# Expert chunks queued between modulation pieces, and modulation products in four column quarters

## The diff under test

The load order interleaves pieces and expert chunks. In layer 0, four pieces come first, then four expert chunks, two pieces, six chunks, two pieces; in layer 1, the last two pieces of set 2 come behind six expert chunks and two pieces of set 1 behind eight, and two more pieces of set 1 move behind the layer's last chunk. `place_chunks` orders the buffers so that pieces take the raw buffers and the first expert chunks the borrowed ones. Each modulation product becomes four, of 32 output rows and 128 columns each, in column quarters of TensorE; the diagonal is picked with one multiplication and one reduction. Some products and sums of the second routing stage stand later, one product is moved into `enter`, and TensorE's expert stage no longer waits for the end of routing on the other engines.

```diff
 def load_list(k):
     late = [(s, n) for s in range(2) for n in range(ADA_PARTS)]
-    follow = {0: late[0:8]}
+    follow = {0: late[0:4], k.MOE0[0] + 3: late[4:6], k.MOE0[0] + 9: late[6:8]}
     follow[k.FIRST[("latent",)] + 1] = late[8:14]
-    follow[k.FIRST[("attout",)] + 3] = [(2, n) for n in range(ADA_PARTS)] + late[14:18]
-    follow[k.MOE0[1] + MOE_CHUNKS - 1] = late[18:24]
+    follow[k.FIRST[("attout",)] + 3] = [(2, n) for n in range(ADA_PARTS - 2)]
+    follow[k.MOE0[1] + 5] = [(2, n) for n in range(ADA_PARTS - 2, ADA_PARTS)]
+    follow[k.MOE0[1] + 7] = late[14:16]
+    follow[k.MOE0[1] + MOE_CHUNKS - 1] = late[16:24]
...
-                    raw_age[r], raw_holds[r] = n - 2 + (w_age[w] + SPLIT_SLOTS) / (n + SPLIT_SLOTS + 1), w_holds[w]
+                    raw_age[r], raw_holds[r] = -2 + (w_age[w] + SPLIT_SLOTS) / (n + SPLIT_SLOTS + 1), w_holds[w]
             for r in range(RAW_IN_W, MOE_RAWS):
-                raw_age[r], raw_holds[r] = n - 1 + (r - RAW_IN_W + 1) / 8, after_route(L, r)
+                raw_holds[r] = after_route(L, r)
+                raw_age[r] = (n + 2 * MOE_RAWS if raw_holds[r][0][0] == "route done" else -1) + (r - RAW_IN_W + 1) / 8
...
-        raw_age[r], raw_holds[r] = n, [("raw free", c)]
+        raw_age[r], raw_holds[r] = n if L is None else n + 4 * MOE_RAWS, [("raw free", c)]
...
 def route_tensor(k, pe, L, T):
...
     logits_tensor(k, pe, name, T - 1)
-    ada_rows(k, pe, L, 1, 7)
+    if L == 0:
+        ada_rows(k, pe, 0, 1, 7)
...
     mm.then_inc(*k.T.step("ranked", L))
     if L == 0:
-        ada_rows(k, pe, 0, 2, 2)
+        ada_rows(k, pe, 0, 2, 7, ADA_HALF)
     if L:
-        for n in range(ADA_PARTS):
-            ada_sums(k, pe, 2, n, 6)
-        pe.wait_ge(*k.after("modulation", 2))
+        ada_rows(k, pe, 1, 1, 7)
     pe.wait_ge(*k.after("places", L))
...
     if L:
-        pe.wait_ge(*k.after("ada picked", 1, 1))
-        ada_rows(k, pe, 1, 2, 7)
+        for n in range(ADA_PARTS - 2):
+            ada_sums(k, pe, 2, n, 7)
+        ada_sums(k, pe, 2, ADA_PARTS - 1, 7)
...
-def ada_rows(k, pe, s, g, bank, pieces=None):
-
-    for n in pieces or (2 * g, 2 * g + 1):
+def ada_rows(k, pe, s, g, bank, at=0):
+
+    for n in (2 * g, 2 * g + 1):
         pe.wait_ge(*k.after("raw", (s, n)))
         w = k.RAW[k.RAW_AT[(s, n)]]
         for i in range(4):
             f = 4 * (n % 2) + i
-            mm = pe.matmul(k.PS[:, bank, :], k.CS[:, f:f + 1].to_broadcast([P, P]), w[:, i * ADA_COLS:(i + 1) * ADA_COLS],
-                           start=(f == 0), stop=(f == DK - 1))
+            moving = w[:, i * ADA_COLS:(i + 1) * ADA_COLS].rearrange("p (a q c) -> p q a c", q=ADA_SIDES, c=ADA_SIDE)
+            for q in range(ADA_SIDES):
+                side = slice(q * ADA_SIDE, (q + 1) * ADA_SIDE)
+                mm = pe.matmul(k.PS[side, bank, at:at + 4 * ADA_SIDE].rearrange("p (a c) -> p a c", a=4),
+                               k.CS[:, f:f + 1].to_broadcast([P, ADA_SIDE]), moving[:, q, :, :], start=(f == 0), stop=(f == DK - 1))
...
 def enter_tensor(k, pe):
+    ada_rows(k, pe, 1, 2, 3, ADA_HALF)
     ada_rows(k, pe, 1, 3, 3)
...
-UNBARRED = [("tensor", "even_in"), ("tensor", "mlp"), ("tensor", "fox_in")]
+UNBARRED = [("tensor", "moe"), ("tensor", "even_in"), ("tensor", "mlp"), ("tensor", "fox_in")]
```

More of the change, by code:

```diff
@@ L165 @@
 ADA_COLS = 2 * 3 * D // ADA_PARTS
+ADA_SIDE = 32
+ADA_SIDES = P // ADA_SIDE
+ADA_HALF = 4 * ADA_SIDE
 def load_list(k):
     late = [(s, n) for s in range(2) for n in range(ADA_PARTS)]
-    follow = {0: late[0:8]}
+    follow = {0: late[0:4], k.MOE0[0] + 3: late[4:6], k.MOE0[0] + 9: late[6:8]}
     follow[k.FIRST[("latent",)] + 1] = late[8:14]
-    follow[k.FIRST[("attout",)] + 3] = [(2, n) for n in range(ADA_PARTS)] + late[14:18]
-    follow[k.MOE0[1] + MOE_CHUNKS - 1] = late[18:24]
+    follow[k.FIRST[("attout",)] + 3] = [(2, n) for n in range(ADA_PARTS - 2)]
+    follow[k.MOE0[1] + 5] = [(2, n) for n in range(ADA_PARTS - 2, ADA_PARTS)]
+    follow[k.MOE0[1] + 7] = late[14:16]
+    follow[k.MOE0[1] + MOE_CHUNKS - 1] = late[16:24]
     for n in range(ADA_PARTS):
@@ L215, in place_chunks @@
                     r = RAW_SLOTS + 2 * w + i
-                    raw_age[r], raw_holds[r] = n - 2 + (w_age[w] + SPLIT_SLOTS) / (n + SPLIT_SLOTS + 1), w_holds[w]
+                    raw_age[r], raw_holds[r] = -2 + (w_age[w] + SPLIT_SLOTS) / (n + SPLIT_SLOTS + 1), w_holds[w]
             for r in range(RAW_IN_W, MOE_RAWS):
-                raw_age[r], raw_holds[r] = n - 1 + (r - RAW_IN_W + 1) / 8, after_route(L, r)
+                raw_holds[r] = after_route(L, r)
+                raw_age[r] = (n + 2 * MOE_RAWS if raw_holds[r][0][0] == "route done" else -1) + (r - RAW_IN_W + 1) / 8
         r = min((s for s in raw_age if L is not None or s < RAW_SLOTS), key=lambda s: raw_age[s])
         k.RAW_AT[c], k.RAW_AFTER[c] = r, raw_holds.get(r, [])
-        raw_age[r], raw_holds[r] = n, [("raw free", c)]
+        raw_age[r], raw_holds[r] = n if L is None else n + 4 * MOE_RAWS, [("raw free", c)]
         if L is not None:
             if c == k.MOE0[L] + MOE_CHUNKS - 1:
+                raw_age = {s: age - 4 * MOE_RAWS for s, age in raw_age.items()}
                 for w in range(SPLIT_SLOTS):
@@ L484, in pool_vector @@
     V = k.V
+    dve.tensor_reduce(k.SIDE[:, :], const(k, "ident").rearrange("p (q c) -> p c q", q=ADA_SIDES), AX.X, ALU.add).then_inc(*V.step())
     bands_vector(k, dve)
@@ L662, in route_vector @@
     if L:
-        ada_piece(k, dve, 2, ADA_PARTS - 2)
-        ada_piece(k, dve, 2, ADA_PARTS - 1)
+        ada_piece(k, dve, 2, ADA_PARTS - 4)
+        ada_piece(k, dve, 2, ADA_PARTS - 3)
     if L == 0:
@@ L715, in route_vector @@
             *V.step())
-    else:
-        ada_pick(k, dve, 1, 1, 7)
     hits, sel = k.HITS[:, :, 0:T, :], k.CHOSE[:, :, 0:T, :]
@@ L770, in route_vector @@
                       place.unsqueeze(2).to_broadcast([P, 2 * T, P]), ALU.is_equal).then_inc(*V.step("places", L))
-    if L:
-        ada_done(k, dve, 2)
     dve.wait_ge(*k.after("table made", L))
@@ L788, in route_vector @@
     dve.tensor_scalar(k.BEI[0:1, 0:OVER], k.BE[0:1, :], float(3 * NE * L), None, ALU.add).then_inc(*V.step("experts", L))
-    if L:
-        ada_pick(k, dve, 1, 2, 7)
     dve.wait_ge(*k.after("group exp", L))
@@ L802, in route_vector @@
         ada_pick(k, dve, 0, 1, 7)
-        ada_pick(k, dve, 0, 2, 2)
+        ada_pick(k, dve, 0, 2, 7, ADA_HALF)
         ada_pick(k, dve, 0, 3, 3)
+    else:
+        ada_piece(k, dve, 2, ADA_PARTS - 2)
+        ada_piece(k, dve, 2, ADA_PARTS - 1)
+        ada_done(k, dve, 2)
+        ada_pick(k, dve, 1, 1, 7)
 def store_rows(k, pool, L, T):
@@ L1645, in attout_vector @@
         if half:
-            for n in range(6, ADA_PARTS - 2):
+            for n in range(6, ADA_PARTS - 4):
                 ada_piece(k, dve, 2, n)
@@ L1687, in ada_rows, with ada_pick @@
             f = 4 * (n % 2) + i
-            mm = pe.matmul(k.PS[:, bank, :], k.CS[:, f:f + 1].to_broadcast([P, P]), w[:, i * ADA_COLS:(i + 1) * ADA_COLS],
-                           start=(f == 0), stop=(f == DK - 1))
+            moving = w[:, i * ADA_COLS:(i + 1) * ADA_COLS].rearrange("p (a q c) -> p q a c", q=ADA_SIDES, c=ADA_SIDE)
[3 more added lines that the diff above has]
+                               k.CS[:, f:f + 1].to_broadcast([P, ADA_SIDE]), moving[:, q, :, :], start=(f == 0), stop=(f == DK - 1))
         mm.then_inc(*k.T.step("raw free", (s, n)))
     k.T.mark("ada rows", s, g)
-def ada_pick(k, dve, s, g, bank):
+def ada_pick(k, dve, s, g, bank, at=0):
     dve.wait_ge(*k.after("ada rows", s, g))
     dve.wait_ge(*k.V.now())
[L1698 to L1702, removed]
+    rows = k.PS[:, bank, at:at + 4 * ADA_SIDE].rearrange("p (a c) -> p a c", a=4)
+    dve.tensor_tensor(rows, rows, k.SIDE[:, :].unsqueeze(1).to_broadcast([P, 4, ADA_SIDE]), ALU.mult).then_inc(*k.V.step())
+    dve.wait_ge(*k.V.now())
+    dve.tensor_reduce(k.MODC[:, s, 4 * g:4 * g + 4], rows, AX.X, ALU.add).then_inc(*k.V.step("ada picked", s, g))
 def ada_total(k, s, n):
@@ L1734, in ada_sums @@
     for i in range(4):
-        at = 4 * (n // 2) + i
+        at = (HALF - 3 * DK if s == 2 else 0) + 4 * (n // 2) + i
         mm = pe.matmul(k.PS[:, bank, at:at + 1], ada_total(k, s, n)[:, i * P:(i + 1) * P], const(k, "ones")[:, 0:1], start=True, stop=True)
@@ L1748, in ada_done @@
         dve.wait_ge(*k.after("ada sums", s, ADA_PARTS - 1))
-        src = k.PS[:, 6 if s == 2 else 3, 0:3 * DK]
+        src = k.PS[:, 7, HALF - 3 * DK:HALF] if s == 2 else k.PS[:, 3, 0:3 * DK]
         dve.tensor_copy(k.MODC[:, s, 2 * DK:3 * DK], src[:, 2 * DK:3 * DK]).then_inc(*k.V.step())
@@ L1927, in enter_vector @@
     spread_vector(k, dve, 0, 1, k.UTE)
+    dve.wait_ge(*k.after("ada rows", 1, 3))
+    ada_pick(k, dve, 1, 2, 3, ADA_HALF)
     ada_pick(k, dve, 1, 3, 3)
@@ L3390, in program @@
     k.AID = k.at("assignments", [P, 4 * (XT + 1)], k.end, I32)
+    k.SIDE = k.at("side_ident", [P, ADA_SIDE], k.end)
```

## The computation

```python
def ada_mod(c, w, b):                      # four of these, w is 1024 x 3072
    m = (jax.nn.silu(c) @ w + b)[:, None, :]
    shift, scale, gate = jnp.split(m, 3, axis=-1)
    return shift, scale, 1.0 + gate
...
    def expert_block(args):                # w_gate, w_up: 1024 x 256, w_down: 256 x 1024
        e, xb = args
        return (jax.nn.silu(xb @ w_gate[e]) * (xb @ w_up[e])) @ w_down[e]
```

## Baseline

| what | value |
|---|---|
| median of 3 runs | 2548.28 us (2539.88 to 2549.58) |
| the profiled execution | 2534.56 us, span 2532.5 us |
| TensorE busy | 2309.3 us, 91% of the span |
| VectorE busy | 1246.9 us, 49% |
| ScalarE busy | 781.9 us, 31% |
| chain that ended last: TensorE | 74% |
| chain that ended last: VectorE, DMA | 16%, 4% |
| granted TensorE clock, mean | 0.951 of full |

### Profiler output for the unedited kernel

How to read it: one execution, slowest core, us unless ns; L and a number is a source line. 1 busy time by engine, 2 the same in 40 slices (tenths; PEclk the granted TensorE clock), 3 DMA queues, 4 the chain that set the end, 5 groups by cost and what they waited for, 6 DMA issues and landing times.

```text
span 2532.5 us, 27589 instructions
## 1 busy us (share of the span) xinstructions
PE 2309.3 (91%) x10608; PEld 1586.9 (63%) x10608; DVE 1246.9 (49%) x1906; ACT 781.9 (31%) x1367; POOL 125.7 (5%) x154
## 2 busy tenths in 40 slices
PE   6899997998889999799788999998987888999997
PEld 4533333876744333377567888876666776788886
DVE  5411114556731111578456555558747845633455
ACT  4211113455211111453124232233316642422321
POOL 1111110000001111100000000000000000000000
PEclk9999998999889999899779999999989999999999
DMA  5799996220679998532013443322100031322320
GB/s 204 264 394 401 388 363 234 92 67 1 227 304 399 385 390 335 197 116 94 23 50 108 150 150 127 123 100 84 67 17 1 1 133 67 104 87 100 117 75 34
DMA packets 90850, 416.19 MB, mean 164 GB/s; under 512 B 16600, under 2 KB 16960, under 8 KB 51408
## 3 DMA queue, kind: packets, MB, share of 16 engines
q1 hardware_dynamic: 71024, 373.26, 38.7%
q0 software_dynamic: 19696, 41.17, 4.5%
HBM read 516.34 MB, written 31.98 MB: 217 GB/s over the span
## 4 chain that ended last, share of the span: by engine, by line
PE 74%; DVE 16%; DMA 4%; ACT 3%; issue 2%; SPq 0%; POOL 0%; DVEq 0%; ACTq 0%; POOLq 0%
PE psum L109 15%; PE psum L110 15%; PE psum L111 14%; PE psum L868 13%; PE psum L891 6%; PE psum L1688 2%; DVE w_low L309 2%; PE psum L858 2%; DMA raw_in_x<-in_moe 1%; DMA raw<-in_ada 1%; DVE w_low L1032 1%; DVE ada_sums L1723 1%; ACT w_high L285 1%; DVE gla_head L2361 1%; DMA rows<-in_rows 1%
## 5 line engine op out<-in xcount | busy, mean ns | idle before, releaser
L309 DVE TENSOR_TENSOR w_low<-raw,w_high 128x2048 fp32r<-128x2048 f32 (+2 forms) x110 | 245.5, 2238 | 249.6 <-ACT w_high L285 235.5
L109 PE MATMUL psum<-x_high,w_high 128*128 128x512 f32 x848 | 348.1, 410 | 16.7 <-DVE x_low L1032 9.8
L110 PE MATMUL psum<-x_high,w_low 128*128 128x512 f32 x848 | 339.3, 400 | 0.0
L111 PE MATMUL psum<-x_low,w_high 128*128 128x512 f32 x848 | 337.3, 398 | 0.0
L285 ACT ACTIVATE w_high<-raw 128x2048 fp32r<-128x2048 f32 (+2 forms) x110 | 204.7, 1870 | 297.7 <-PE psum L111 280.5
L111 PE MATMUL psum<-w_low,mlp_high 128*128 128x512 f32 x512 | 202.2, 395 | 0.0
L110 PE MATMUL psum<-w_high,mlp_low 128*128 128x512 f32 x512 | 201.5, 393 | 0.0
L109 PE MATMUL psum<-w_high,mlp_high 128*128 128x512 f32 x512 | 200.5, 392 | 0.9 <-DVE mlp_low L1032 0.9
L109 PEld LDWEIGHTS psum<-x_high,w_high 128*128 128x128 f32 x848 | 160.5, 189 | 64.1 <-ACT u_tile L1818 6.9
L110 PEld LDWEIGHTS psum<-x_high,w_low 128*128 128x128 f32 x848 | 160.2, 189 | 43.8 <-issue 6.3
L111 PEld LDWEIGHTS psum<-x_low,w_high 128*128 128x128 f32 x848 | 160.4, 189 | 39.1 <-issue 0.6
(11 more groups left out here) (552 smaller groups left out, 4120.0 us busy)
## 6 DMA issues: line engine op xcount, KB each, us to landing
raw<-in_moe SPq DMA_DIRECT2D x72, 1024.0 KB
raw_in_x<-in_moe SPq DMA_DIRECT2D x72, 1024.0 KB
raw<-in_mlp SPq DMA_DIRECT2D x64, 1024.0 KB
raw_in_high<-in_moe SPq DMA_DIRECT2D x54, 1024.0 KB
raw_in_low<-in_moe SPq DMA_DIRECT2D x54, 1024.0 KB
raw<-in_ada SPq DMA_DIRECT2D x48, 1024.0 KB
raw_extra<-in_moe SPq DMA_DIRECT2D x36, 1024.0 KB
raw<-in_evin SPq DMA_DIRECT2D x10, 1024.0 KB
```

Of the source, the lines that this page charges most:

```text
L109: pe.matmul(out, ah, bh, start=first, stop=False)
L110: pe.matmul(out, al, bh, start=False, stop=False)
L111: return pe.matmul(out, ah, bl, start=False, stop=last)
L309: dve.tensor_tensor(wl[:, 0:w], k.RAW[k.RAW_AT[c]][:, 0:w], wh[:, 0:w].bitcast(F32), ALU.subtract).then_inc(*k.V.step("low", c))
```

## On the chip

About level: a run takes 0.3% less time than it did.

| | median us | runs, lowest to highest |
|---|---|---|
| before | 2542.73 | 14, 2531.46 to 2549.58 |
| after | 2534.59 | 14, 2532.83 to 2537.19 |
| ratio | 0.997 | 95% interval 0.9957 to 0.9984 |

The change gives 8.1 us where 56 were forecast. The profiled runs differ by 1.6 us only (2534.56 and 2532.94 us), since the one of before was a quick one.

A forecast was written before the change was run, and what follows sets the result against it. Up to 1,120 us the loads decide two starts, and TensorE paces itself inside the expert layers. Gains of 26 + 22 + 12 = 60 us, less some 4 us, make 56 us: 2,492 us, range 2,470 to 2,520.

The forecast's parts named there:

- the first term: Start of both expert layers: 26 us gained in layer 0 and 22 us in layer 1.
- five products on the chain: Modulation products of 6.95 us each, cut to about 2 us in quarters; 12 us of 25 counted as gain.
- The stalls: First chunks of both expert layers: stalls of 29.36 us in layer 0, 26 to go, and 17.67 us in layer 1.
- The mechanism: Load queue: ten layer 0 expert chunks go ahead of the last modulation pieces and fit before the layer starts.
- a 9.1 us product: Ahead of layer 1's experts: it leaves the path with the stall, a gather of about 4 us remains; 22 us gained.
- The 12 us for the quarters: Five modulation products on the chain: 12 us gained of 25, as VectorE's routing often ends just behind them.
- The loss at the end of the second layer: End of layer 1: two more pieces there cost some 4 us.

## Review

### Why the prediction was wrong

The forecast was 2,492 us, 56 us gained; measured were 2534.6 us, 8.1 us gained. It had three terms: 48 us at the start of the two expert layers (two stalls for chunks, and one modulation product), 12 us from modulation products done in column quarters, and 4 us lost at the end of the second layer. It set out from a median of three runs, 2548.3 us; that of fourteen is 2542.7 us. The first two terms failed, and one run divides the miss between them. With the products ahead of the second routing at full width again, the rest of the change gained 20.6 us (2543.6 to 2523.0 us), where 44 were forecast. Against that run the quarters cost 11.6 us, where 12 us gained were forecast. So about 23 us of the miss are the first term and 24 us the second.

**The main cause of the small gain: the shorter first product left TensorE at half clock for the pooling matmuls.** The quarters are quick, as forecast: a product of 6.95 us takes 1.95 us (64 records) at full clock. But the first one ran at the lower of TensorE's two levels, 3.85 us for its 64 records, and ended at 26.0 us, and TensorE then idled 3.52 us until VectorE had the pooling inputs ready. The wide product, 10.09 us long, had run up to the pooling matmuls, and they ran at full clock. After, the eight groups of pooling matmuls ran at 0.50, 3.40 us each instead of 1.91, and the routing began at 77.3 us instead of 68.1. Three runs show that this is the cause. The quarters alone, in the kernel before, cost 8.7 us (2552.3 us against 2543.6). With only the first product wide again the changed kernel took 2527.6 us. With that product kept in quarters and worked through three times it took 2522.4 us, 12.2 us less than the changed kernel, for more work. Whether the short work alone or the idle time behind it too kept the clock down was not tried apart. The Trainium skill, TensorE: Matmul & The Clock Gate, Part 1, says that "the default state is throttled, and activity releases the throttle"; the tripled product agrees, 64 records in 3.64 us at first and in 1.93 us at the end. The forecast took every duration of before as it stood, counted five products on the chain that ended last and not this one, which stands on it too, and never asked what the engine's shortened work had done for the work behind it.

**The stalls were misread: pieces of 29.36 and 17.67 us were taken for idle time, of which there was 11.5 us.** These pieces, each for a chunk on the chain of what ended last, were taken as time in which TensorE stood. On TensorE's own timeline the waits for chunks add up to 11.5 us in the first trace of before and 13.9 us in a second one; in most of the rest TensorE was working on chunks that had come. The mechanism was right: in the changed kernel no wait for an expert chunk is left. Its size was not. The expert layers became shorter by 7.1 and 5.8 us (298.3 to 291.2 and 296.8 to 291.0). The 20.6 us that the whole change is worth without those quarters are more than the idle time; how they split between the order of the loads, the moved products and the missing wait at the start of the experts was not tried.

**In layer 1 a 9.1 us product left the path and another group took its place.** The stage that routes tokens to the second layer's experts ended with that product; the forecast took it off the path. In the traces, TensorE did the moved column sums of another modulation set there instead:

```profile
719.12 9.36 PE L1688 MATMUL psum<-raw,condition 128*128 128x512 f32 x16
...
730.44 1.06 PE L858 MATMUL psum<-const,xg 128*128 128x128 f32 x8 [1.96 <-DVE gate L800]
```

```profile
720.34 8.67 PE L1745 MATMUL psum<-const,ada_sums 128*128 128x1 f32 x40
729.64 1.87 PE L1745 MATMUL psum<-const,ada_sums 128*128 128x1 f32 x8 [0.63 <-DVE ada_sums L1732]
731.37 1.95 PE L865 MATMUL psum<-const,xg 128*128 128x128 f32 x8
```

Before is on top, after below; between the table of expert rows and the experts there are about 11 us in both. The diff showed the move; the forecast removed one and forgot the other. The sums also ran at the lower clock level, 0.50 from 720 to 730 us: the 48 records take 10.5 us here and 5.83 us in the second trace of before, at a granted 0.97. And ahead of the table TensorE now waits 4.04 and 0.60 us for the modulation chunks of the product that was moved there. What either is worth to the end was not tried.

**The 12 us for the quarters had the wrong sign.** Even without the first product's loss they come to nothing: with the products ahead of the second routing wide the kernel took 2523.0 us, with them in quarters and the clock of the pooling stage restored 2522.4 us, 0.6 us less. By one trace of each, gains and losses cancel. In quarters, the way from the first expert layer's end to the second routing is 2.7 us shorter (285.4 us for 288.1). But the first routing is 3.7 us longer (39.2 us for 35.5), at a granted clock of 0.81 for 1.00: TensorE waits for VectorE between the shorter products, and the routing's own matmuls, on which VectorE waits, are slower, 5.6 us for 3.1 in three groups. The Trainium skill, TensorEngine Tiling (Array Packing), Theoretical Speedup, gives up to four times for 32 columns; 6.95 to 1.95 us is 3.6 times, so the trace agrees, and the end didn't feel it.

**The loss at the end of the second layer came out near its number**, 5.2 us in the traces for 4 forecast, though this stretch also holds a product that was moved into it. The last scatter of expert rows takes longer beside the modulation pieces, which fill the DMA engines there; the chain of before, then of after:

```profile
1027.19 2.06 DMA expert_rows<-yb,table
```

```profile
1022.43 5.89 DMA expert_rows<-yb,table
```

From 1,015 to 1,030 us the rate is 384 GB/s, where it was 89. That the pieces slow the scatter is read from the traces; no run undid it.

**A part of the 8.1 us is spread.** A traced run of before at 2545.9 us had much of its second routing at half clock, 46.6 us instead of 37.3. The profile that the forecast was made from had a run of 2534.6 us, so the traces compared first show 1.7 us of the gain only.

### What to carry to other kernels

A DMA piece on a chain of waits is time in which a transfer was under way; before it is counted as gain, look on the waiting engine's timeline for the idle time in brackets. Before shortening work on TensorE, see what runs behind it: here the matmuls behind the shortened product ran at half clock and took 3.40 us a group for 1.91, and a filler that kept the engine at work (some 4 us more, of records with unused results) was worth more than the saving. And when work is moved, look for where it lands: a group that leaves the path and one that enters it cancel.

### What the hardware showed that was not expected

Adding 128 matmul records without use, some 4 us more of TensorE's time, made the kernel 12.2 us faster. The granted clock of a window isn't always to be trusted: with the quarters alone in the kernel before it read 1.00 from 30 to 45 us, while the matmuls took the 0.41 us of half clock, and with the first product tripled it read 1.00 from 20 to 30 us, while 64 records took 3.64 us at first and 1.93 us at the end. The durations and the count of records decide. And the kernel before, unchanged, spreads over 18 us (2531.5 to 2549.6), and its two traces have the same router matmuls at 3.66 and at 6.88 us, on the same input and program.
